# Gates by tanh, finished on VectorE one step later; each pair's second head scaled by ScalarE

### What is the reference?

```python
y_ssm = s5_mixer(ssm_u, ...) * jax.nn.silu(ssm_z)
y_attn = dsa_mixer(q, k, v, q_idx, k_idx, w_idx, ...) * jax.nn.silu(attn_z)
y = jnp.concatenate([y_ssm, y_attn], axis=-1) @ w_out[l]
x = x + gate[:, None, :] * y
```

### Which lines change?

The gates. Instead of copying a gate half out of its bank and taking Silu of it later, ScalarE now writes tanh(x/2) from the bank into `az` or `sz` (`gate_tanh`), in the same step. In the step after, VectorE makes (tanh + 1) times x from that tile and the bank (`gate_silu`, which moves from ScalarE to VectorE) and releases the bank. Since silu(x) is x/2 times (1 + tanh(x/2)), a factor of 0.5 is left over; it goes into the attention's gated product and into the product of `z` with its sigmoid.

The scaling. VectorE still takes the reciprocal and scales the first head of the pair. The second head is scaled by ScalarE (`normed`), at the head of its step; TensorE waits for the one or the other.

The places. Of the four rounds of key selection in steps 2, 3, 6 and 7, two move to steps 1 and 5. The state-space tiles of y are made as their gates come: tile 0 in step 11, tile 1 in step 13, the others after the loop; tile 0 changes places with the third attention tile in the order of y.

```diff
-Y_SSM, Y_ATTN = [3, 4, 5, 6], [0, 1, 2, 7]
+Y_SSM, Y_ATTN = [2, 4, 5, 6], [0, 1, 3, 7]
@@ tensor
-                    pe.wait_ge(p_norm, i + 1)
+                    pe.wait_ge((p_norm, p_norm_act)[r], j + 1)
@@ scalar
+            def normed(i):
+                s = prob(i, i // 8)
+                act.wait_ge(recip_ready, i // 2 + 1)
+                act.activation(s, s, ACT.Identity, scale=stat[:, 3, i:i + 1]).then_inc(p_norm_act, 1)
-            def gate_half(n):
+            def gate_tanh(n):
                 gr, half = GATE_HALVES[n]
-                bk = pbanks(gr)[half]
                 act.wait_ge(group_done, 2 * gr.g + half + 1)
-                settle(act.copy((az, sz)[n // 4][:, n % 4, :], bank[bk][:, :]))
-                act.nop().then_inc(bank_free[bk], 1)
-            def gate_silu(x, ms):
-                for m in ms:
-                    ins = act.activation(x[:, m, :], x[:, m, :], ACT.Silu)
-                ins.then_inc(az_ready, 1)
+                act.activation((az, sz)[n // 4][:, n % 4, :], bank[pbanks(gr)[half]][:, :], ACT.Tanh, scale=0.5)\
+                   .then_inc(tanh_ready, 1)
             for j in range(16):
+                normed(2 * j + 1)
                 ...
-                    gate_half(GATE_DONE[j])
+                    gate_tanh(GATE_DONE[j])
-                if j == 7:
-                    gate_silu(az, range(4))
+                if j == 11:
+                    ssm_high(0)
+                if j == 13:
+                    ssm_high(1)
-                if j == 14:
-                    gate_silu(sz, range(3))
-            gate_silu(sz, (3,))
@@ vector
-                    tt(z32[:, m, :], sgb[:, m % 2, :], z32[:, m, :], ALU.mult)
+                    stt(z32[:, m, :], sgb[:, m % 2, :], 0.5, z32[:, m, :], ALU.mult, ALU.mult)
+            def gate_silu(n):
+                gr, half = GATE_HALVES[n]
+                bk, x = pbanks(gr)[half], (az, sz)[n // 4][:, n % 4, :]
+                dve.wait_ge(tanh_ready, n + 1)
+                dve.scalar_tensor_tensor(out=x, in0=x, scalar=1.0, in1=bank[bk][:, :], op0=ALU.add,
+                                         op1=ALU.mult).then_inc(az_ready, 1)
+                dve.wait_ge(az_ready, n + 1)
+                dve.nop().then_inc(bank_free[bk], 1)
-                settle(dve.reciprocal(stat[:, 3, i:i + 2], stat[:, 2, i:i + 2]))
-                for r in range(2):
-                    dve.tensor_scalar(prob(i + r, qt), prob(i + r, qt), stat[:, 3, i + r:i + r + 1], None,
-                                      ALU.mult).then_inc(p_norm, 1)
+                dve.reciprocal(stat[:, 3, i:i + 2], stat[:, 2, i:i + 2]).then_inc(recip_ready, 1)
+                dve.wait_ge(recip_ready, j + 1)
+                dve.tensor_scalar(prob(i, qt), prob(i, qt), stat[:, 3, i:i + 1], None, ALU.mult).then_inc(p_norm, 1)
                 ...
+                if j - 1 in GATE_DONE:
+                    gate_silu(GATE_DONE[j - 1])
-                if j in (2, 3, 6, 7):
+                if j in (1, 3, 5, 7):
                     select_keys(1)
                 ...
+                if j == 11:
+                    ssm_gated(0)
                 if j == 12:
+                    ssm_low(0)
                     attn_gated(2)
                 if j == 13:
                     attn_low(2)
+                    ssm_gated(1)
+                if j == 14:
+                    ssm_low(1)
-            for m in range(4):
-                ssm_gated(m)
-                if m:
-                    ssm_low(m - 1)
+            ssm_gated(2)
+            gate_silu(GATE_DONE[15])
+            ssm_gated(3)
+            ssm_low(2)
             attn_gated(3)
```

More of the change, by code:

```diff
@@ L309, in hybrid_blocks @@
         ki_copied, ki_doubled, wi_ready, wi_row, wi_psum, mod_row, gate_row = sem("ki_copied"), sem("ki_doubled"), sem("wi_ready"), sem("wi_row"), sem("wi_psum"), sem("mod_row"), sem("gate_row")
-        az_ready = sem("az_ready")
+        tanh_ready, az_ready = sem("tanh_ready"), sem("az_ready")
         x_act, kr_psum, k_ready, heads_loaded = sem("x_act"), sem("kr_psum"), sem("k_ready"), sem("heads_loaded")
@@ L324, in hybrid_blocks @@
         lg_psum, lg_ready, p_exp, p_norm = sem("lg_psum"), sem("lg_ready"), sem("p_exp"), sem("p_norm")
+        recip_ready, p_norm_act = sem("recip_ready"), sem("p_norm_act")
         lg_read, pt_psum, pt_ready, pv_psum, pv_read = sem("lg_read"), sem("pt_psum"), sem("pt_ready"), sem("pv_psum"), sem("pv_read")
@@ L985, in _ @@
             for w, gr in enumerate(G["out1"]):
-                gemm(gr, "fm", y_hi, y_lo, need=AT["y"] if w == 0 else None, counts=(4, 5, 6, 7, 8, 8, 8, 8),
+                gemm(gr, "fm", y_hi, y_lo, need=AT["y"] if w == 0 else None, counts=(3, 5, 6, 7, 8, 8, 8, 8),
                      between=(lambda: presummed("norm1")) if w == 3 else None)
@@ L1014, in swa_transposes @@
             def swa_transposes(n):
-                pe.wait_ge(p_norm, 32 + n + 1)
+                pe.wait_ge(p_norm, 16 + n + 1)
                 for kb in range(1 if swa_at(n)[1] == 0 else 2):
@@ L1612, in _ @@
                     attn_kept(j // 4 - 1)
-                if j == 15:
-                    ssm_high(0)
-                    ssm_high(1)
                 if j in GATE_DONE:
-                    gate_half(GATE_DONE[j])
+                    gate_tanh(GATE_DONE[j])
                 if j in GATE_HIGH:
                     gate_high(*GATE_HIGH[j])
-                if j == 7:
-                    gate_silu(az, range(4))
                 if j == 9:
@@ L1624, in _ @@
                     attn_high(1)
+                if j == 11:
+                    ssm_high(0)
                 if j == 12:
                     attn_high(2)
-                if j == 14:
-                    gate_silu(sz, range(3))
-            gate_silu(sz, (3,))
-            ssm_high(2)
+                if j == 13:
+                    ssm_high(1)
+                if j == 15:
+                    ssm_high(2)
             ssm_high(3)
@@ L2351, in attn_gated @@
                 rows = slice(qt * P, qt * P + P)
-                dve.wait_ge(az_ready, 1)
+                dve.wait_ge(az_ready, 4)
                 a = y_attn(qt)
@@ L2359, in attn_gated @@
                     out = by_tile(bank[PV_BANK][:, :])
-                dve.tensor_tensor(by_tile(new_val(a)), out, az[:, :, rows], ALU.mult).then_inc(act_val, 1)
+                dve.scalar_tensor_tensor(out=by_tile(new_val(a)), in0=out, scalar=0.5, in1=az[:, :, rows],
+                                         op0=ALU.mult, op1=ALU.mult).then_inc(act_val, 1)
                 if qt >= 2:
@@ L2370, in ssm_gated @@
             def ssm_gated(m):
-                dve.wait_ge(az_ready, 2 + m // 3)
+                dve.wait_ge(az_ready, 5 + m)
                 dve.tensor_tensor(new_val(y_ssm(m)), z32[:, m, :], sz[:, m, :], ALU.mult).then_inc(act_val, 1)
+            def gate_silu(n):
[6 more added lines that the diff above has]
+                dve.nop().then_inc(bank_free[bk], 1)
             def ssm_low(m):
```

### What did one profiled run look like?

How to read it: one execution, slowest core, us unless ns; L and a number is a source line. 1 busy time by engine, 2 the same in 40 slices (tenths; PEclk the granted TensorE clock), 3 DMA queues, 4 the chain that set the end, 5 groups by cost and what they waited for, 6 DMA issues and landing times.

```text
span 1516.4 us, 19843 instructions
## 1 busy us (share of the span) xinstructions
PE 1481.4 (98%) x8104; PEld 1202.5 (79%) x8104; DVE 828.1 (55%) x1359; ACT 604.1 (40%) x918; POOL 22.2 (1%) x39
## 2 busy tenths in 40 slices
PE   7999999999999999999999999999999999999997
PEld 5766967678887887888889777888887888888887
DVE  7978978865647663334346443543448544443234
ACT  4356335663336553334336434332434323232220
POOL 0020100000000000000000000000000000000000
PEclk9999999999999999999999999999999999999998
DMA  8541542043321112122222212222421323232221
GB/s 344 183 112 57 116 161 90 29 167 139 111 80 61 56 56 73 66 84 84 98 105 86 82 56 84 84 98 97 149 101 57 110 84 112 83 111 77 104 98 56
DMA packets 25001, 151.69 MB, mean 100 GB/s; under 512 B 3568, under 2 KB 6240, under 8 KB 8896
## 3 DMA queue, kind: packets, MB, share of 16 engines
q1 hardware_dynamic: 22304, 136.71, 24.9%
q0 software_dynamic: 2608, 13.72, 3.4%
HBM read 143.83 MB, written 7.88 MB: 100 GB/s over the span
## 4 chain that ended last, share of the span: by engine, by line
PE 89%; DVE 6%; ACT 2%; DMA 2%; issue 1%; SPq 0%; DVEq 0%; ACTq 0%
PE bank L575 87%; DMA w_raw<-wstream 2%; PE bank L1022 1%; PE bank L954 1%; DVE score L2224 1%; DVE tmp L1914 0%; DVE w_lo L1961 0%; DVE win_im L1914 0%; DVE win_re L1914 0%; DVE sgb L1921 0%; DVE y_lo L1987 0%; DVE h_lo L1987 0%; DVE tval L2461 0%; ACT w_hi L1291 0%; DVE score L2209 0%
## 5 line engine op out<-in xcount | busy, mean ns | idle before, releaser
L575 PE MATMUL bank<-h_hi,w_hi 128*128 128x512 f32 (+1 forms) x1104 | 438.6, 397 | 5.3 <-DVE h_lo L2743 2.1
L575 PE MATMUL bank<-h_hi,w_lo 128*128 128x512 f32 (+1 forms) x1120 | 437.3, 390 | 0.0
L575 PE MATMUL bank<-h_lo,w_hi 128*128 128x512 f32 (+1 forms) x1104 | 430.9, 390 | 0.0
L1961 DVE TENSOR_TENSOR w_lo<-w_raw,w_hi 128x2048 fp32r<-128x2048 f32 (+2 forms) x104 | 234.6, 2255 | 250.6 <-ACT w_hi L1291 249.3
L1291 ACT CAST w_hi<-w_raw 128x2048 fp32r<-128x2048 f32 (+2 forms) x108 | 202.7, 1876 | 139.0 <-PE bank L575 132.5
L575 PEld LDWEIGHTS bank<-h_hi,w_hi 128*128 128x128 f32 (+1 forms) x1104 | 207.3, 188 | 61.7 <-issue 17.1
L575 PEld LDWEIGHTS bank<-h_hi,w_lo 128*128 128x128 f32 (+1 forms) x1120 | 210.4, 188 | 45.1
L575 PEld LDWEIGHTS bank<-h_lo,w_hi 128*128 128x128 f32 (+1 forms) x1104 | 207.3, 188 | 41.7 <-issue 0.2
L575 PE MATMUL bank<-y_hi,w_hi 128*128 128x512 f32 x272 | 108.9, 400 | 1.9 <-DVE y_lo L1987 1.9
L575 PE MATMUL bank<-y_hi,w_lo 128*128 128x512 f32 x272 | 106.1, 390 | 0.0
L575 PE MATMUL bank<-y_lo,w_hi 128*128 128x512 f32 x272 | 105.9, 389 | 0.0
(11 more groups left out here) (401 smaller groups left out, 1817.5 us busy)
## 6 DMA issues: line engine op xcount, KB each, us to landing
w_raw<-wstream SPq DMA_DIRECT2D x119, 1024.0 KB, 4.8
w_raw<-wstream SPq DMA_DIRECT2D x4, 768.0 KB, 4.1
bias_rows<-bias_table POOLq DMA_DIRECT2D x1, 2560.0 KB, 11.2
xr<-xT SPq DMA_DIRECT2D x4, 512.0 KB, 5.0
bias<-bias_rows POOLq DMA_DIRECT2D x1, 2048.0 KB, 12.8
xr<-xT SPq DMA_DIRECT2D x1, 2048.0 KB, 8.7
x_saved<-xr POOLq DMA_DIRECT2D x1, 2048.0 KB, 10.4
xr<-x_saved POOLq DMA_DIRECT2D x1, 2048.0 KB, 8.1
```

The source lines that it names most:

```text
L575: return pe.matmul(out, lhsT, rhs, start=start, stop=stop)
L1961: dve.tensor_tensor(w_low_of(s)[:, 0:kt, :], w_raw[:, i % RAW_SLOTS, 0:kt, :], hi_of(s)[:, 0:kt, :].bitcast(f32), ALU.subtract).then_inc(w ...
```

### How fast was the old version?

| | |
|---|---|
| median of three runs | 1520.94 us (1519.44 to 1521.02) |
| the profiled execution | 1518.23 us, its span 1516.4 us, mean granted clock of TensorE 0.995 |
| attention with the gate projections | 239 to 320 us of the span |
| first output projection begins | at 320 us |

### What happened to the run time?

New time over old: 1.0031, so close to no change.

The changed kernel took 1523.73 us (median of 12 executions, 1522.36 to 1528.22) where the kernel before, run beside it, took 1518.53 (12 executions, 1517.06 to 1521.02). The ratio is 1.0031, 95% interval [1.0023, 1.0039], which is 4.7 us of 1518.53 (the two medians differ by 5.2): slower. The prediction was 1524.6, slower by 3.7.

The account below looks back on a forecast made before the run. TensorE, busy 98% of the span, was taken to bound the kernel. New waits of 9.3 us less old losses of 5.6 cost 3.7, giving 1521.9, or 1524.6 carried to the runs' median; range 1518.6 to 1529.0.

Parts of the forecast that it names:

- items 1 and 2: TensorE waits 0.9 us at pair 0 (ScalarE's scaling behind a cast); 1.1 each at pairs 2 and 6 (gate plus selection).
- item 3: Steps 8 and 4: VectorE's added gate makes TensorE wait 0.7 us at step 8, an estimated 0.35 at step 4.
- item 4: Step 10: VectorE's masking, weight parts, gate, products and scaling take 7.0 us against TensorE's 5.6; wait 1.4.
- item 5: Step 12: ScalarE's scaling stands behind tanh, weight half and a cast of y; TensorE waits 1.3 us.
- item 6: Steps 14 and 15: VectorE slower than TensorE over steps 13 and 14; waits 1.4 us together, replacing the old 0.61.
- Item 7: The end: chain from the last gate's last matmul to the fourth tile of y, about 4.1 us; waits 1.05 in all.
- prices: Assumed costs per operation: gate on VectorE 0.69 to 0.78 us, ScalarE's full-width scaling 0.62 to 0.72; upper ends taken.
- What goes: Old losses in the attention stretch and first output projection: waits 2.6 and 1.5 us, clock loss 1.5; sum 5.6.
- A: Rival: faster, VectorE's shorter queue without 16 scalings decides and only the end's 1.05 us stays; 1516.4 us; chance 0.12.
- B: Rival: no change, waits absorb each other; step 12's stall shrinks the last two waits from 2.45 to about 1; 1523.1; chance 0.28.
- C: Rival: more cost, the clock falls again behind new waits; one fall 1526.1 us, two 1527.6; chance 0.15.
- D: Rival: tanh needs table loads, 2 x 1.28 us at each of eight gates, 20 us on ScalarE; chance under 0.01.

Follow-up runs that it names:

- spread order: Changed kernel with both heads scaled by VectorE and VectorE's gates, selections, y products and low parts placed by each step's slack; ratio 0.9971 to the kernel before.
- three edits together: Changed kernel with both heads scaled by VectorE, selections back in steps 2, 3, 6 and 7, gates finished between scaling and masking; ratio 0.9995 to the kernel before.

### Why was the prediction right, and where it was off?

| item | place | predicted | idle in the profile |
|---|---|---|---|
| 1 | pair 0, ScalarE | 0.9 | 0.74 |
| 2 | pairs 2 and 6 | 1.1 each | 1.19, 1.13 |
| 3 | pairs 8 and 4 | 0.7, 0.35 | 0.78, 0.40 |
| 4 | pair 10 | 1.4 | 1.58, and 0.30 inside the row |
| 5 | pair 12, ScalarE | 1.3 | 1.23 |
| 6 | pairs 14 and 15 | 1.4 | 0.86, and 0.24 inside the row |
| 7 | the end | 1.05 | 1.01 |
| none | pair 13, ScalarE | 0 | 0.31 inside the row |
| | sum | 9.3 | 8.92, with the insides of pairs 10 and 14 9.5, of pair 13 too 9.8 |

Each wait came where it was said and from the engine that was said, and one more came that was not, inside pair 13. The edits show the causes: items 1 and 2 went when the cast and the selection were moved alone, item 3 when the gate was, item 4 fell to 0.24 without the products; item 5 lost 0.5 with its cast, and item 6 fell to 0.2 in the spread order, where much was moved at once. Item 7 is as it was in every kernel with the gates by tanh; no edit tests its chain (whose terms sum to 4.0, not 4.1).

Item 4 was short since pair 10's second head, too, is late: VectorE's first scaling ends at 291.43, ScalarE's comes behind it, and the six transposes take 1.18 in place of the 0.88 that they take without it. A wait inside VectorE was too small in the sum: its queue waits for the gate's own end before it releases the bank (`gate_silu`), here 0.25, and the products and the reciprocal come only then.

```profile
288.68 0.68 DVE L2379 SCALAR_TENSOR_TENSOR sz<-sz,bank 128x512 f32<-128x512 f32 x1
289.61 1.29 DVE L2358 SCALAR_TENSOR_TENSOR tval<-q,az 128x512 f32<-128x512 f32 x2 [0.25 <-DVE sz L2379]
290.82 0.16 DVE L2394 RECIPROCAL stat<-stat 128x2 f32<-128x2 f32 x1
291.01 0.42 DVE L2396 TENSOR_SCALAR sgb<-sgb,stat 128x384 f32<-128x384 f32 x1
```

Item 5 is the chain that was named, row by row: tanh, weight half, cast, scaling, and TensorE starts at 303.56.

```profile
300.84 0.60 ACT L1582 ACTIVATE sz<-bank 128x512 f32<-128x512 f32 x1
301.33 1.04 ACT L1574 CAST w_hi<-w_raw 128x1024 fp32r<-128x1024 f32 x1
302.26 0.63 ACT L1300 CAST y_hi<-tval 128x512 fp32r<-128x512 f32 x1
302.78 0.73 ACT L1554 ACTIVATE sgb<-sgb,stat 128x512 f32<-128x512 f32 x1
```

Of the prices, the gate was at its lower bound, the scaling at its upper one (0.40 at 128 wide, 0.62 at 384, 0.73 at 512):

```profile
L2379 DVE SCALAR_TENSOR_TENSOR az<-az,bank 128x512 f32<-128x512 f32 x4 | 2.7, 681 | 0.0
L1554 ACT ACTIVATE sqb<-sqb,stat 128x384 f32<-128x384 f32 x2 | 1.2, 620 | 0.0
```

Even so 0.82 to 0.83 passes from the gate's start to the next operation of VectorE in steps 1, 3, 5 and 7, and 0.93 in step 9, the 0.78 of the sum and a little more, since VectorE waits for the gate's own end.

What goes was 5.8 instead of 5.6: the low clock behind pair 9 cost 1.7, not 1.5, as a part of it lies outside the window that I read. New waits of 9.5 less 5.8 make 3.7, the number forecast, yet the stretch grew by 4.5. Most of the missing 0.8 is ScalarE's second heads again. At pair 13, where my sum had nothing, they are late as well, too briefly for the view to print a wait: a cast of y stands ahead of the scaling, and the eight transposes take 1.40 where they take 1.09, 0.31 more. And at pairs 0 and 12 I took a wait for its idle time alone. One transpose takes 0.33, two back to back 0.44, so the second adds only 0.11; with a wait between them it adds its whole 0.33, 0.22 more than the idle time. Pair 12's eight lose as much (0.66 and 0.66 for 1.09).

```profile
240.24 0.33 PE L955 MATMUL bank<-cst,sgb 128*128 128x128 f32 x1
301.68 0.66 PE L955 MATMUL bank<-cst,sgb 128*128 128x128 f32 x4
308.28 1.40 PE L955 MATMUL bank<-cst,sqb 128*128 128x128 f32 x8
```

```profile
307.72 0.62 ACT L1595 CAST y_hi<-tval 128x512 fp32r<-128x512 f32 x1
308.24 0.73 ACT L1554 ACTIVATE sqb<-sqb,stat 128x512 f32<-128x512 f32 x1
```

Together (0.31 and twice 0.22) that is 0.75. The mere number of waits is not the reason: the stretch less its printed waits is 78.5 in the spread order with three of them, 78.4 in the three edits together with six and 78.7 with both heads scaled by VectorE and ten, but 79.8 in the changed kernel with eleven. Less the 0.75 and the 0.54 inside the rows of pairs 10 and 14 it is 78.5 there, too.

The absolute time owes something to luck. I added the change to the median of the three runs shown, 1520.94; over twelve it is 1518.53. A base 2.4 too high and a cost 1.5 too low (5.2 between the medians) nearly cancel. The 1523.73 even lies under the 1524.0 at which slower was to begin; it is slower against the base that was measured beside it. My chance for slower rested on a forecast only 0.6 above the bound, and the measured 4.7 us lies 1.7 above that bound.

The rivals. A (the shorter queue of VectorE wins) is out: its busy time is the same, 828.2 against 828.1, and undoing the scaling makes the kernel faster. B (waits absorb each other) is a mechanism at work, but a small one: at most 0.5 of item 6, and about 0.5 at pair 12 where that was tried, not 1.5. C (the clock falls again) did not happen in the profiled execution; behind the same wait at pair 10 it did in three other kernels, so it is likely a part of the spread of the times. D (table loads at each tanh) is out: the tanh at 300.84 starts right behind a copy (from 300.48, 0.46), and the trace has no table load between 234.66, ahead of the loop, and 328.27, behind the last gate. Of the rule that the prediction took from the Trainium skill (page "ScalarE: Activation LUTs", section "Rules for kernel authors"), multiplications on VectorE and not on ScalarE, the runs say that the move did not pay, but that the price did not decide: ScalarE's scaling lost 1.2 us for what stood ahead of it, and where nothing did it lost nothing that the traces can tell.

### What carries over to other kernels?

For each result that the bounding engine waits for, list what stands ahead of it in the queue of the engine that makes it, and set that against the slack at that place: the changed kernel and the spread order have the same gates, VectorE is busier in the spread order (832.7 against 828.2 us), and yet its stretch is 9.0 us shorter. Of a result in two halves list both, since a late second half can cost time inside a row where no wait is printed. Do it for all places before moving one, since a wait often covers the next lag: taking the Silus out brought pair 10's 0.66, and moving one cast brought 1.25 elsewhere. Where differences are below the spread of the executions, compare the stretch between two landmarks of the trace and read the granted clock beside it.

### What did the runs show of the hardware?

The clock's falls are not fixed by the program. A wait of 1.54 to 1.60 at pair 10 stands in six profiled executions; behind three of them the granted clock fell (to 0.50, the lower of its two levels, for a whole window of 2 us), behind the other three it stayed 1.00. One and the same kernel had 0.83 from 440 to 450 us in one execution and 1.00 in another on another chip, behind equal waits of 0.93 and 0.97. Such a fall costs 1.7 us, 0.11% of this kernel, more than some of the edits changed. What decides between the two I did not find.
